# GpSimd's low-half subtractions: eight instructions of 128x256 per weight chunk in place of four of 128x512

## The diff under test

`low_part` cuts a chunk into eighths. GpSimd does one eighth per instruction (128x256, where the chunk is 2048 elements wide), eight instructions for a chunk. VectorE's calls cover the same ranges as before in one instruction each. The order of chunks, the waits and the one semaphore rise at the end of a chunk stay.

```diff
             hi, lo = split_part(kind, n)
-            quarter = KD * (WINC[n][1] - WINC[n][0] if kind == "win" else CH) // 4
-            per = 1 if by_pool(kind, n) else last - first
-            for at in range(first, last, per):
-                w = slice(at * quarter, (at + per) * quarter)
+            eighth = KD * (WINC[n][1] - WINC[n][0] if kind == "win" else CH) // 8
+            per = 1 if by_pool(kind, n) else 2 * (last - first)
+            for at in range(2 * first, 2 * last, per):
+                w = slice(at * eighth, (at + per) * eighth)
                 ins = eng.tensor_tensor(lo[:, w], chunk(kind, n)[:, w], hi[:, w].bitcast(F32), ALU.subtract)
```

## What the kernel has to compute

```
h = rms_norm(x, g_norm1[l]) * (1.0 + sc1) + sh1
(q_a, kv_lat, iq, iw, ik, q_b, kc, vc, ks, vs, kw, vw, br_gate, mg) = jnp.split(h @ w_in, _split_points(), axis=-1)
...
merged = g_a * (o_a @ w_up_a) + g_b * (o_b @ w_up_b)
return merged @ w_out
...
x = x + gt2 * hier_moe(h, ...)
return rms_norm(x, g_final)
```

## Where the time went without the edit

| | |
|---|---|
| time, median of 3 runs | 504.96 us (504.47 to 505.56) |
| the profiled execution: its time, its span | 505.56 us, 503.8 us |
| TensorE busy | 432.0 us (86%) |
| VectorE busy | 228.9 us (45%) |
| ScalarE busy | 166.3 us (33%) |
| GpSimd busy | 100.0 us (20%), 92 instructions |
| GpSimd's subtractions (L574) | 95.8 us, 72 instructions, mean 1364 ns |
| GpSimd idle before them, released by ScalarE's high half | 150.7 us |
| DMA | 161.22 MB, mean 320 GB/s |

### Profiler output for the unedited kernel

The page is one execution under the profiler, slowest core; times in us unless marked ns, Lnnn a source line. Parts: engine busy times, 40 slices in busy tenths (PEclk is TensorE's granted clock), DMA queues, the critical chain, the costliest instruction groups (busy, mean ns, idle before and its releaser), DMA issues.

```text
span 503.8 us, 9827 instructions
## 1 busy us (share of the span) xinstructions
PE 432.0 (86%) x4075; PEld 325.4 (65%) x4075; DVE 228.9 (45%) x608; ACT 166.3 (33%) x317; POOL 100.0 (20%) x92
## 2 busy tenths in 40 slices
PE   1679999999999999899998999999946948568873
PEld 0349999986987877699997756666523525233531
DVE  1342260436676895477537545645450503304013
ACT  4045533464566647514447111211110101100013
POOL 3005998454344050000800000000000000000000
PEclk9959999999999999999999999999996978789988
DMA  7997986523928888795997669999999999999972
GB/s 281 412 346 216 350 263 187 167 85 105 393 89 292 290 339 335 259 392 197 420 420 318 228 263 383 397 392 411 420 423 420 420 420 423 419 421 421 411 287 88
DMA packets 54596, 161.22 MB, mean 320 GB/s; under 512 B 5801, under 2 KB 31506, under 8 KB 42770
## 3 DMA queue, kind: packets, MB, share of 16 engines
q1 hardware_dynamic: 53984, 159.96, 83.4%
q10 hardware_dynamic: 498, 0.55, 0.3%
q0 software_dynamic: 64, 0.02, 0.0%
HBM read 159.47 MB, written 1.05 MB: 319 GB/s over the span
## 4 chain that ended last, share of the span: by engine, by line
PE 54%; SPq 23%; DVE 9%; DMA 7%; ACT 4%; issue 2%; DVEq 0%
PE bank L1805 20%; SPq L675 17%; PE bank L2183 8%; DMA ring<-in_w_ada_dram 5%; PE bank L2066 5%; SPq L715 5%; PE bank L2200 4%; ACT probs L917 3%; PE bank L2139 2%; DMA ring<-in_w_expert_down_dram 2%; PE bank L1776 2%; PE bank L2230 2%; PE bank L1906 1%; DVE probs L1307 1%; PE bank L1976 1%
## 5 line engine op out<-in xcount | busy, mean ns | idle before, releaser
L574 POOL TENSOR_TENSOR ring_lo<-ring,whi 128x512 fp32r<-128x512 f32 x72 | 95.8, 1364 | 150.7 <-ACT whi L815 150.7
L2183 PE MATMUL bank<-ring,xgT 128*32 128x256 f32 (+1 forms) x480 | 61.6, 449 | 15.4 <-DMA fifth<-in_w_expert_gate_dram 6.4
L2183 PE MATMUL bank<-extra,xgT 128*32 128x256 f32 (+1 forms) x224 | 47.8, 434 | 12.3 <-DMA ring<-in_w_expert_gate_dram 6.3
L815 ACT ACTIVATE whi<-ring 128x2048 fp32r<-128x2048 f32 (+1 forms) x26 | 47.1, 1823 | 21.9 <-DMA ring<-in_w_in_dram 21.9
L2183 PEld LDWEIGHTS bank<-ring,xgT 128*32 128x32 f32 (+1 forms) x480 | 33.3, 134 | 31.2 <-issue 23.1
L1676 DVE SCALAR_TENSOR_TENSOR thg<-thg,bank 128x256 f32<-128x256 f32 x10 | 4.2, 422 | 106.9 <-ACT thg L1040 106.9
L1040 ACT ACTIVATE thg<-bank 128x256 f32<-128x256 f32 x10 | 3.8, 385 | 127.2 <-PE bank L2183 127.2
L1805 PE MATMUL bank<-whi,hThi 128*128 128x256 f32 (+1 forms) x144 | 41.0, 285 | 1.2 <-DVE hTlo L1171 1.2
L1805 PE MATMUL bank<-ring_lo,hThi 128*128 128x256 f32 (+1 forms) x144 | 40.7, 283 | 0.0
L1805 PE MATMUL bank<-whi,hTlo 128*128 128x256 f32 (+1 forms) x144 | 40.6, 282 | 0.0
L2183 PEld LDWEIGHTS bank<-extra,xgT 128*32 128x32 f32 (+1 forms) x224 | 23.8, 130 | 20.4 <-issue 18.1
(11 more groups left out here) (374 smaller groups left out, 1007.3 us busy)
## 6 DMA issues: line engine op xcount, KB each, us to landing
ring<-in_w_ada_dram SPq DMA_DIRECT2D x24, 1024.0 KB, 9.9
ring<-in_w_expert_down_dram SPq DMA_DIRECT2D x17, 1024.0 KB, 18.0
ring<-in_w_expert_up_dram SPq DMA_DIRECT2D x17, 1024.0 KB, 11.6
ring<-in_w_in_dram SPq DMA_DIRECT2D x16, 1024.0 KB, 11.2
ring<-in_w_expert_gate_dram SPq DMA_DIRECT2D x13, 1024.0 KB, 17.1
extra<-in_w_expert_gate_dram SPq DMA_DIRECT2D x7, 1024.0 KB, 13.8
extra<-in_w_expert_up_dram SPq DMA_DIRECT2D x7, 1024.0 KB, 13.0
early<-in_w_expert_gate_dram SPq DMA_DIRECT2D x6, 1024.0 KB, 11.2
```

The source lines that it names most:

```text
L574: ins = eng.tensor_tensor(lo[:, w], chunk(kind, n)[:, w], hi[:, w].bitcast(F32), ALU.subtract)
L815: act.activation(split_part(kind, n)[0][:, w], chunk(kind, n)[:, w], ACT.Copy).then_inc(first_hi if half == 0 else whi_ready, 1)
L2183: ins = pe.matmul(bank[2 + pb][rows_of, part * FF:(part + 1) * FF], xgT[d % 2][:, k, pb * P + j * width:pb * P + (j + 1) * width], home_of ...
```

## Measured

Run time stayed within half a per cent, up by 0.48%.

The change makes the kernel slower by half a per cent: the ratio to the kernel before is 1.0048, with a 95% interval of 1.0028 to 1.0068. The medians of 22 runs each are 509.24 us (506.35 to 511.99) and 507.13 us (504.30 to 509.97). The kernel before thus spreads over more than the three runs that the prediction had (504.96 us), and the ratio is what counts; it is not the quotient of the two medians, which is 1.0042.

What follows compares the result with a forecast made beforehand. The prediction took TensorE to bound the input projection where the change acts; one longer wait at `win3` was to pass through to the end, 504.96 + 0.6 = 505.6 us, range 504.6 to 507.4.

Steps and rivals of the forecast that it cites:

- The fixed cost of an instruction: GpSimd's cost beyond an instruction's elements, 117 to 181 ns; four more per chunk make it 0.47 to 0.72 us longer.
- The wait at `win3`: Input projection: `win3`, without slack, comes about 0.5 to 0.7 us later and TensorE waits that long, once.
- The later chunks have microseconds of slack: Chunks behind `win4`, itself with 1.1 us in hand, are ready microseconds before TensorE wants them.
- the delay doesn't grow: Behind `win4`, GpSimd at 5.5 to 5.8 us a chunk stays at or just under TensorE's 5.76 us.
- the sum, 504.96 + 0.6 us: Whole kernel: the one delay at `win3` passes through to the end, giving 505.6 us.
- a way to a gain: Rival: around 180 us, where both subtract, shorter instructions free VectorE and GpSimd, fixed cost hidden; 504.5 us, no separate chance.
- The predicted 505.6 us: Whole-kernel time, range 504.6 to 507.4; chances: faster by over 0.2% 0.07, within 0.2% 0.68, slower by over 0.2% 0.25.

## Afterwards

### Why the prediction was wrong

The main cause of the measured outcome is that a row of short GpSimd instructions without a gap can keep VectorE out for tens of microseconds. In the changed kernel one VectorE product, 0.87 us long before, was held for 32.44 us, until GpSimd's row of 64 subtractions, the chunks `win3` to `mg1`, ended at 94 us; TensorE then waited 3.0 us for what VectorE had to deliver. It doesn't happen in every execution: in three profiled ones with all of `win2` to `mg1` in eighths the longest hold before 90 us was 0.8, 5.1 and 32.4 us. If an execution with the long hold loses about 4.1 us and another one 0.6 us, the timed 2.4 us (3.6 us in a later set of 12 runs of the same kernel) are explained, as an estimate, if about one half (nearly nine tenths) of the executions have the long hold.

What carries this: with one wait that breaks GpSimd's row at 61 us, and every instruction of the change in place, the median fell from 511.17 to 508.0 us on one chip, and the ratio to the kernel before from 1.0071 to 1.0026. The two intervals (1.0048 to 1.0094 and 0.9994 to 1.0059) overlap a little, but 10 of 12 executions of the change took over 510.2 us and only one of 12 with the break. With the pieces left at 128x512 and GpSimd's gaps closed by one more subtraction of 128x224 for each chunk, the ratio was 1.0007 (0.9980 to 1.0033), apart from the change's own interval: a row without a gap costs this only with short pieces in it. With the small pieces used only behind `mg1` the ratio was 0.9998, and 0.9981 with pieces of 128x128 there: their number alone costs nothing measurable. That the missing gap is needed too rests on the one break. A gap is not the only thing that ends a hold, either: the one of 5.1 us, and one of 12.03 us with pieces of 128x128, ended in the middle of a row.

Point by point:

- The fixed cost of an instruction was put at 117 to 181 ns, from fills and selects of two sizes. It is right: in the execution with the long hold a chunk in eighths took 44.70 / 8 = 5.59 us against 5.05 us, 0.13 us for each of four instructions more, and cut into sixteen pieces 6.83 us, 0.15 us each.
- The wait at `win3`, forecast at 0.5 to 0.7 us, once: right. TensorE waited 0.5 and 0.6 us there in two traces (0.4 us in the one with the break). With `win3` alone in eighths the wait was 0.6 us, and the timed ratio 1.0005 couldn't tell it from nothing. In the first profiled execution after the change a low TensorE clock (0.50 from 40 to 44 us) had given GpSimd a lead of 3.3 us, and the wait was absent.
- "The later chunks have microseconds of slack" and "the delay doesn't grow": this step failed. As far as TensorE waits for GpSimd it is true. But the sum, 504.96 + 0.6 us, followed GpSimd's output to TensorE only and put a wait of TensorE for VectorE at nothing; in the execution with the long hold it was 3.0 us. At 5.6 to 5.7 us a chunk against 5.76 us GpSimd just keeps up, and what it gave up for that were its two gaps, 0.66 us before 79.95 us and 0.71 us before 85.71 us. A held VectorE could have come in there, still 5 to 12 us ahead of 91 us, when VectorE makes `kvn`, the normalised latent that TensorE waits for; that is argued from where the long holds ended, for no trace with these gaps has a long hold. Nothing in the forecast looked at VectorE in that stretch.
- That shorter GpSimd instructions let VectorE in sooner was named as a way to a gain. Each hold that ends does get shorter (0.6 to 0.8 us in place of 1.2 to 1.4 us for the rotary products), but no gain was measured, and the long holds came only with the short pieces: the one place where the forecast thought of the two engines together had the sign wrong.
- The predicted 505.6 us was 0.13% above the three runs then known; measured were 0.48%. Of the 3.6 us between 505.6 and the measured 509.24 us, 2.2 us are the starting level: 504.96 us was the median of three runs, and 22 runs gave 507.13 us.

The Trainium skill, "SBUF — State Buffer", section "Who interferes with whom", says that a VectorE instruction with two SBUF inputs, or in a two-port mode, and a GpSimd instruction that reads SBUF exclude each other, and that the one that comes first holds the shared ports for the whole instruction. The kinds agree: what was held is a product of two SBUF tiles in one execution and a `tensor_scalar` in the others, which the section lists among those that can enter a two-port mode; in which mode it ran no trace here shows. By that rule the hold should be one GpSimd instruction; the traces show one of 1.2 to 1.5 us behind pieces of 128x512, and 32.44 us, some 46 instructions, behind pieces of 128x256. The measurement decides.

Not settled is what makes one execution hold VectorE for long and another not, what ends a hold inside a row, and at what length of instruction it begins: between 128x512 and 128x256 nothing was tried. With `win4` to `mg1` in eighths one profiled execution held a VectorE operation for 35.57 us, while the timed ratio was only 1.0013 (0.9985 to 1.0042). A part of the 4.6 us between the first two profiled spans is neither the clock nor a hold: the last weights landed 11.80 us after their issue before and 13.00 us after the change.

### What to carry to other kernels

An engine that only just keeps up with its consumer has no gaps left; ask who else used them. Where GpSimd and VectorE both read SBUF, keep GpSimd's instructions long, or break its row with a wait on the VectorE result that matters; here that break left GpSimd idle for 0.30 us. And when the timed loss is several times what the two profiles explain, profile more executions: the cause may show in some of them only.

### What the runs showed of the hardware

- One VectorE instruction can wait through dozens of GpSimd instructions: 32.44 us and 35.57 us, both ending within 0.15 us of the end of GpSimd's row; 12.03 us in a row of 128x128 pieces and 5.10 us in one of 128x256, both ending inside the row. Behind pieces of 128x512, in a row of 45 us without a gap too, it waited for about one instruction, up to 1.5 us. The profile books the hold as VectorE's busy time: the page of the held execution shows VectorE busy for 254.5 us in place of 228.2 us.
- A GpSimd subtraction of 128x512 took 1.26 us back to back (5.05 / 4), of 128x256 0.70 us, of 128x128 0.43 us.
- TensorE's granted clock was 0.50 from about 39 to 45 us in one of two executions of the same kernel, with the same instructions ahead of it, and what followed up to 95 us came 3.3 to 3.5 us later than in the kernel before.
